# Pairing the square roots of a gated recurrence: both of two steps in the odd step, the scans one step behind

**Profiler page.** One profiled execution on the slowest core, in us unless ns is written; L12 is line 12 of the kernel. 1 busy time (PEld: TensorE's weight loads), 2 busy tenths in 40 slices (PEclk: granted clock), 3 DMA queues, 4 the chain that ended last, 5 costly groups with the idle time before them and its releaser, 6 DMA issues.

```text
span 3201.8 us, 37394 instructions; the slowest of 8 cores (3179.8 to 3201.8 us)
## 1 busy us (share of the span) xinstructions
PE 2947.3 (92%) x13870; PEld 1367.2 (43%) x14144; DVE 1238.1 (39%) x1703; ACT 968.7 (30%) x1230; POOL 138.6 (4%) x253
## 2 busy tenths in 40 slices
PE   5877998998899999999999987988899999999996
PEld 2434544444344444444443433444344444444442
DVE  2765565276521111111125485476411111111127
ACT  3864544175520010100113374375410100100114
POOL 1100000000000000000000000000000000000000
PEclk8988999999999999999999998999999999999998
DMA  9986777422554433444338733314263444444422
GB/s 147 159 147 120 140 132 133 132 80 72 87 92 79 78 72 75 79 79 77 72 65 140 157 71 89 102 66 98 42 115 71 77 79 79 75 73 77 79 40 105
DMA packets 75855, 300.46 MB, mean 94 GB/s; under 512 B 10784, under 2 KB 26272, under 8 KB 46752
## 3 DMA queue, kind: packets, MB, share of 16 engines
q0 software_dynamic: 48400, 255.97, 43.8%
q1 hardware_dynamic: 27280, 42.08, 4.3%
HBM read 503.64 MB, written 25.17 MB: 165 GB/s over the span
## 4 chain that ended last, share of the span: by engine, by line
PE 77%; ACT 7%; DVE 7%; issue 5%; DMA 3%; DVEq 0%; ACTq 0%; POOL 0%; POOLq 0%
PE pd L452 45%; PE pd L485 14%; PE pd L440 8%; PE pd L693 2%; PE pd L469 2%; PE pd L513 2%; DVE G L1170 2%; ACT xb L894 1%; DMA ring<-w_o 1%; PE pd L498 1%; DMA xb<-xpT 1%; DVE G L1171 1%; PE pd L496 1%; ACT xf L891 1%; DVE xf L1048 1%
## 5 line engine op out<-in xcount | busy, mean ns | idle before, releaser
L452 PE MATMUL pd<-xb,ring 128*128 128x512 bf16 x3514 | 771.3, 379 | 3.7
L452 PE MATMUL pd<-tb,ring 128*128 128x512 bf16 x3010 | 660.8, 379 | 3.3
L947 ACT ACTIVATE G<-pd 128x1024 f32<-128x1024 f32 (+1 forms) x152 | 134.6, 886 | 1352.1 <-PE pd L452 1275.7
L452 PEld LDWEIGHTS pd<-xb,ring 128*128 128x128 bf16 x3584 | 350.6, 98 | 422.9
L452 PEld LDWEIGHTS pd<-tb,ring 128*128 128x128 bf16 x3072 | 300.6, 98 | 362.5
L1227 DVE TENSOR_TENSOR tb<-G 128x1024 bf16<-128x1024 f32 (+1 forms) x152 | 160.3, 1057 | 708.2 <-ACT G L947 708.2
L485 PE MATMUL pd<-tb,ring 128*128 128x512 bf16 x1756 | 407.2, 382 | 10.5 <-DMA ring<-w_ff 8.6
L440 PE MATMUL pd<-xb,ring 128*128 128x512 bf16 x1495 | 353.8, 386 | 36.4 <-DMA ring<-w_in 23.1
L1130 DVE TENSOR_TENSOR xf<-xf,pd 128x512 f32<-128x512 f32 (+1 forms) x128 | 122.1, 954 | 483.8 <-PE pd L452 359.4
L485 PEld LDWEIGHTS pd<-tb,ring 128*128 128x128 bf16 x1792 | 176.3, 99 | 224.4 <-issue 16.8
L1128 DVE SCALAR_TENSOR_TENSOR xf<-xf,pd 128x512 f32<-128x512 f32 (+1 forms) x160 | 126.7, 792 | 333.2 <-PE pd L452 179.7
(11 more groups left out here) (112 smaller groups left out, 1951.0 us busy)
## 6 DMA issues: line engine op xcount, KB each, us to landing
ring<-w_ff POOLq DMA_DIRECT2D x128, 1024.0 KB, 8.5
ring<-w_in POOLq DMA_DIRECT2D x26, 1024.0 KB, 10.5
ring<-w_out POOLq DMA_DIRECT2D x16, 1024.0 KB, 10.3
xf<-xT SPq DMA_DIRECT2D x32, 512.0 KB, 14.0
ring<-ns POOLq DMA_DIRECT2D x16, 1024.0 KB, 5.1
outT<-xf SPq DMA_DIRECT2D x64, 256.0 KB, 5.8
ring<-w_k POOLq DMA_DIRECT2D x8, 1024.0 KB, 20.7
ring<-w_q POOLq DMA_DIRECT2D x8, 1024.0 KB, 15.0
```

What stands on the lines that cost most here:

```text
L452: ins = e.matmul(PD[b][:, tt * 512:(tt + 1) * 512], lhsT=ring[:, s, k * BW + off:k * BW + off + 128], rhs=src[:, k, tt * 512:(tt + 1) * 51 ...
L947: e.activation(out=out, in_=b, func=AF.Relu).then_inc(a_relu, 1)
```

**Starting point.**

| what | value |
|---|---|
| profiled execution, time | 3203.34 us |
| its span (slowest core, 6) | 3201.8 us |
| PE busy | 2947.3 us, 92% |
| VectorE (DVE) busy | 1238.1 us, 39% |
| ScalarE (ACT) busy | 968.7 us, 30% |
| chain that ended last | PE 77%, ACT 7%, DVE 7%, issue 5%, DMA 3% |
| DMA busy tenths, first eight slices of 80 us | 9 9 8 6 7 7 7 4 |
| recurrence, pass 0 and pass 1 | about 40 to 560 us and 1820 to 1966 us |
| PE busy from 137 to 176 us | 17.14 of 39.00 us, DMA share 1.05 |
| PE busy from 246 to 300 us | 41.00 of 54.00 us, DMA share 0.61 |

**Task.**

```python
xh = causal_depthwise_conv(x @ w_in_lru, conv_w, conv_b)      # width 4
r = sigmoid(xh @ w_a + b_a)                                   # block-diagonal gates
i = sigmoid(xh @ w_x + b_x)
log_a = -8.0 * r * softplus(-lam)
a = exp(log_a)
mult = sqrt(-expm1(2.0 * log_a)); mult = 1.0 at t == 0
h = associative_scan(a * h_prev + mult * i * xh)              # along the sequence
y = h * gelu(x @ w_in_gate)                                   # then, with the pooling half, @ w_out
```

**Modification.** ScalarE makes the square roots of an even step and of the odd step after it together, at the root's place in the odd step. The result no longer overwrites the first gate's tile but goes into the second gate's (`s_thi`), once VectorE has used that gate. The scan writes over the decay tile (`s_a`). VectorE's work from the root onward is split into `scan_in` and `scan_out`; an even step's comes late in the odd step, an odd step's at the head of the next even step, ahead of the convolution, and the last two follow each other at the end. Semaphores are moved to match.

```diff
...
-        def s_tha(i, n=T):
-            return sv(THA_OFF, i, 1024, 0, n)
+        def s_tha(i):
+            return sv(THA_OFF, i, 1024, 0, T)
 
         def s_a(i):
             return sv(A_OFF, i, 1024, 0, T)
 
-        def s_thi(i):
-            return sv(THI_OFF, i, 1024, 0, T)
+        def s_thi(i, n=T):
+            return sv(THI_OFF, i, 1024, 0, n)
 
         def s_qr(st, lo, n):
             return sv(Q_OFF if st % 2 == 0 else R_OFF, 0, 1040, lo, n)
@@ -800,6 +800,7 @@
             def lru(p):
 
 
+
                 n, base, off = chain(p)
                 for step in range(-2, n):
                     ahead = step + 1 - off
@@ -810,7 +811,7 @@
                         ti = step % 2
                         e.wait_ge(m_ga, i + 1)
                         if i >= 2:
-                            e.wait_ge(d_y, i - 1)
+                            e.wait_ge(a_mult, i - 1)
                         e.activation(out=s_tha(ti), in_=PD[2][:, :], func=AF.Tanh, bias=col(dp, P_HBA + j),
                                      scale=0.5).then_inc(a_ta, 1)
                         if p == 0 and 0 <= ahead < 8 and ahead % 2:
@@ -819,6 +820,8 @@
                             e.activation(out=car_p[:, 32 * g:32 * g + 32], in_=half(SB["halo", ahead // 2], 0, 32),
                                          func=AF.Copy).then_inc(a_halo, 1)
                         e.wait_ge(m_gx, i + 1)
+                        if i >= 2:
+                            e.wait_ge(d_bt, i - 1)
                         e.activation(out=s_thi(ti), in_=PD[pd_gx(p, step)][:, :], func=AF.Tanh, bias=col(dp, P_HBX + j),
                                      scale=0.5).then_inc(a_ti, 1)
                     if early:
@@ -840,13 +843,17 @@
                         i, j = base + step, head(p, step)
                         ti = step % 2
                         e.wait_ge(a_ta, i + 1)
+                        if i >= 2:
+                            e.wait_ge(d_y, i - 1)
                         e.activation(out=s_a(ti), in_=s_tha(ti), func=AF.Exp, bias=col(dp, P_CH + j),
                                      scale=col(dp, P_CH + j)).then_inc(a_exp, 1)
                         e.activation(out=s_tha(ti), in_=s_tha(ti), func=AF.Exp, bias=col(dp, P_C + j),
                                      scale=col(dp, P_C + j)).then_inc(a_exp2, 1)
-                        e.wait_ge(a_exp2, i + 1)
-                        e.activation(out=s_tha(ti), in_=s_tha(ti), func=AF.Sqrt, bias=1.0,
-                                     scale=-1.0).then_inc(a_mult, 1)
+                        for i2 in range(i - 1, i + 1) if step % 2 else ():
+                            e.wait_ge(a_exp2, i2 + 1)
+                            e.wait_ge(d_in, i2 + 1)
+                            e.activation(out=s_thi(i2 % 2), in_=s_tha(i2 % 2), func=AF.Sqrt, bias=1.0,
+                                         scale=-1.0).then_inc(a_mult, 1)
                     big_out(p, ahead, 0)
                     if 0 <= step + 1 < n:
                         i, k = base + step + 1, (step + 1) % 3
@@ -1034,13 +1041,50 @@
                 ins.then_inc(d_mix, 1)
                 kv_out(groups, 2 * h + 1)
 
+            def scan_in(p, step):
+
+                n, base, off = chain(p)
+                i, k, ti = base + step, step % 3, step % 2
+                e.wait_ge(a_mult, i + 1)
+                if p == 0 and step < 8:
+                    e.memset(s_thi(ti, 1), 1.0).then_inc(d_rst, 1)
+                    e.wait_ge(d_rst, step + 1)
+                elif p == 0 and step >= off:
+                    e.tensor_scalar(out=s_thi(ti, 1), in0=s_thi(ti, 1), scalar1=col(pp, C_FLAG),
+                                    scalar2=col(pp, C_OMF), op0=ALU.mult, op1=ALU.add).then_inc(d_rst, 1)
+                    e.wait_ge(d_rst, 8 + step - off + 1)
+                e.wait_ge(d_in, i + 1)
+                e.scalar_tensor_tensor(out=s_xc(k), in0=s_xc(k), scalar=0.5, in1=s_thi(ti),
+                                       op0=ALU.mult, op1=ALU.mult).then_inc(d_bt, 1)
+
+            def scan_out(p, step):
+
+                n, base, off = chain(p)
+                i, j, k, ti = base + step, head(p, step), step % 3, step % 2
+                e.wait_ge(a_exp, i + 1)
+                e.wait_ge(d_bt, i + 1)
+                after(d_step.up(e.tensor_tensor_scan(out=s_a(ti), data0=s_a(ti), data1=s_xc(k),
+                                                     initial=car_h[:, j:j + 1], op0=ALU.mult, op1=ALU.add)))
+                if p == 0 and 8 <= step < 16:
+                    ins = e.tensor_scalar(out=car_h[:, j:j + 1], in0=s_a(ti)[:, T - 1:T],
+                                          scalar1=col(pp, C_FLAG), scalar2=None, op0=ALU.mult)
+                else:
+                    ins = e.tensor_copy(out=car_h[:, j:j + 1], in_=s_a(ti)[:, T - 1:T])
+                if step >= off:
+                    after(d_step.up(ins))
+                    e.wait_ge(a_gate, 8 * p + step - off + 1)
+                    ins = e.tensor_tensor(out=tb[:, 8 + j, :], in0=s_a(ti), in1=tb[:, 8 + j, :], op=ALU.mult)
+                ins.then_inc(d_y, 1)
+
             def lru(p):
                 n, base, off = chain(p)
                 groups = []
                 for step in range(-2, n):
                     r = step + 2 - off
                     last, groups = groups, kv_groups(p, step)
-                    main = step >= off
+                    if step > 0 and step % 2 == 0:
+                        scan_in(p, step - 1)
+                        scan_out(p, step - 1)
                     if 0 <= step + 1 < n:
                         i, j, k = base + step + 1, head(p, step + 1), (step + 1) % 3
                         e.wait_ge(a_conv, i + 1)
@@ -1072,46 +1116,27 @@
                             e.wait_ge(d_cu, i - 7 if i < 16 else i - 1)
                         e.tensor_copy(out=s_u(k, 12, 4), in_=car_u[:, j, :]).then_inc(d_uc, 1)
                     if 0 <= step:
-                        i, j, k, ti = base + step, head(p, step), step % 3, step % 2
+                        i, k, ti = base + step, step % 3, step % 2
                         e.wait_ge(a_ti, i + 1)
-                        after(d_step.up(e.scalar_tensor_tensor(out=s_xc(k), in0=s_thi(ti), scalar=1.0, in1=s_xc(k),
-                                                               op0=ALU.add, op1=ALU.mult)))
+                        e.scalar_tensor_tensor(out=s_xc(k), in0=s_thi(ti), scalar=1.0, in1=s_xc(k),
+                                               op0=ALU.add, op1=ALU.mult).then_inc(d_in, 1)
                     if r < 0:
                         kv_out(groups, 1)
                     elif step + 1 < n:
                         kv_out(last, 6)
-                    if 0 <= step:
-                        e.wait_ge(a_mult, i + 1)
-                        if p == 0 and step < 8:
-                            e.memset(s_tha(ti, 1), 1.0).then_inc(d_rst, 1)
-                            e.wait_ge(d_rst, step + 1)
-                        elif p == 0 and main:
-                            e.tensor_scalar(out=s_tha(ti, 1), in0=s_tha(ti, 1), scalar1=col(pp, C_FLAG),
-                                            scalar2=col(pp, C_OMF), op0=ALU.mult, op1=ALU.add).then_inc(d_rst, 1)
-                            e.wait_ge(d_rst, 8 + step - off + 1)
-                        after(d_step.up(e.scalar_tensor_tensor(out=s_xc(k), in0=s_xc(k), scalar=0.5, in1=s_tha(ti),
-                                                               op0=ALU.mult, op1=ALU.mult)))
+                    if step > 0 and step % 2:
+                        scan_in(p, step - 1)
                     if r < 0:
                         kv_out(groups, 2)
                     elif step + 1 < n:
                         kv_out(last, 7)
-                    if 0 <= step:
-                        e.wait_ge(a_exp, i + 1)
-                        after(d_step.up(e.tensor_tensor_scan(out=s_tha(ti), data0=s_a(ti), data1=s_xc(k),
-                                                             initial=car_h[:, j:j + 1], op0=ALU.mult, op1=ALU.add)))
+                    if step > 0 and step % 2:
+                        scan_out(p, step - 1)
                     if r < 0:
                         kv_out(groups, 3)
-                    if 0 <= step:
-                        if p == 0 and 8 <= step < 16:
-                            ins = e.tensor_scalar(out=car_h[:, j:j + 1], in0=s_tha(ti)[:, T - 1:T],
-                                                  scalar1=col(pp, C_FLAG), scalar2=None, op0=ALU.mult)
-                        else:
-                            ins = e.tensor_copy(out=car_h[:, j:j + 1], in_=s_tha(ti)[:, T - 1:T])
-                        if main:
-                            after(d_step.up(ins))
-                            e.wait_ge(a_gate, 8 * p + step - off + 1)
-                            ins = e.tensor_tensor(out=tb[:, 8 + j, :], in0=s_tha(ti), in1=tb[:, 8 + j, :], op=ALU.mult)
-                        ins.then_inc(d_y, 1)
```

(7 more changed lines are left out.)

**Outcome.** The edit saved 0.73% of the run time.

The changed kernel's time is 0.9927 of the kernel before (95% interval 0.9904 to 0.9951), 23 us of 3201.54; timed again later it is 0.9925 (0.9886 to 0.9964). Ratios and times here leave out executions in which one die ran disturbed, at a lower clock; where only one or two were left, their times are given without an interval, and the trace with the table loads put back, which is of such an execution, is read only in stretches and on cores that show no lower clock than the other traces. The profiled execution took 3184.59 us, its slowest core (3) 3183.1 us.

What follows compares the result with a forecast made beforehand. TensorE, stopping for ScalarE, was taken to bound pass 1's recurrence; transfers, then nearly full ScalarE and VectorE, pass 0. Pass 1 gains 10 less 3 us, pass 0 gains 2 and loses 2: 7 us faster, 3194 us, range 3179 to 3209.

Steps and rivals of the forecast that it cites:

- Pass 1, gain: In pass 1's recurrence, TensorE's waits for the first gate's tanh and for the bf16 copy shrink, 10 us together.
- 3 us back: In pass 1's odd steps the second root waits for a VectorE product behind the convolution, delaying the copy: 3 us lost.
- 2 us lost: In pass 0's light steps, the odd step's term and scan precede the even step's convolution; with the later second root, 2 us lost.
- perhaps 2 us: In pass 0, the main steps were to gain perhaps 2 us.
- Before 176 us transfers bound pass 0: In pass 0 before 176 us, transfers set the time, so no gain was expected there.
- The strongest way to a slower kernel: In pass 0's twelve even steps, about 2 us of delay each holds up convolution and next gates: 3216 us; slower 0.20.

**Why the prediction had the direction right and a third of the size.**

Forecast: 7 us faster, from 7 in pass 1 and nothing in pass 0, with the largest single chance (0.41) on a change within 0.3%. Measured: 23 us or 0.7%, 12 us of them in the recurrence of pass 1 and 9 in pass 0 from step 9 on; the remaining 2 us are less than the waits for transfers differ from run to run. That the median time, 3181.28 us, still lies in the stated range of 3179 to 3209, near its low end, is owed to the width of the range and not to the sum. Of the 16 us that the sum missed, some 5 lie in pass 1, 7 in the main steps of pass 0 (14 on, in which TensorE also makes the gate and pooling projections) and 2 in the light steps before them; the last 2 are not placed.

- **The main cause is the table loads that pairing saves.** With one tiny square root in each even step, which brings both loads of a pair back and leaves everything else, the kernel took 3194.97 us, 10 below the old kernel (3205.23 on that chip) instead of 23: 13 of the 23 us. It is a single time, but the stages bear it out: 7.2 us in pass 1 (152.0 for 144.8, on every core) and some 5 in pass 0 (356.1, on four cores, for 350.8, where kernels with the same code in pass 0 lay between 349.3 and 350.9). Of both together the tiny roots themselves, 0.2 us in each of 16 pairs, can be 3 us at most. VectorE's new order alone, with a root in each step as before, was worth 6.4 us. What is left, some 4 us by subtraction (23 - 13 - 6.4), would be the root that leaves the even steps; that is argued, for no run isolates it.
- **Pass 1, gain: right.** The prediction took 5 us off TensorE's wait for the first gate's tanh and 5 off its wait for the copy. They fell by 4.3 us (11.4 to 7.1) and 5.6 (11.6 to 6.0). A wait of 1.7 us of the pool matmuls for VectorE went too, unforeseen.
- **Pass 1, "3 us back": wrong.** The second root of a pair waits for a VectorE product behind the convolution, and the prediction let the copy and the gates pay for it. ScalarE does stand idle 25.6 us over pass 0, but when the roots were put in the first gate's tile and waited for nothing, pass 1 took 145.1 us, as with the wait (144.8 and 144.9). In an odd step of the changed kernel the copy ended at 1888.2 us and the gate that reads it ran at 1889.27, behind the input projection: the wait filled slack.
- **Light steps of pass 0, "2 us lost": mis-sized.** The prediction let the odd step's term (the gated input times the root) and scan hold up the even step's convolution on VectorE. They do: the time from the first tap of step 1 to that of step 2 grew from 11.3 to 13.2 us, as foreseen. But the odd steps give it back, 11.4 to 9.7 us from step 0 to step 1, their tanh having no load ahead of it. From step 9 to step 14 it took 80.6 us before and 80.9 after.
- **Main steps of pass 0, "perhaps 2 us": the step that failed.** They gave 9.4 us. The prediction sized them without a row. 5.5 us came in step 14 alone, where a copy from PSUM stood behind term and scan on VectorE, and TensorE waited 7.95 us for it, now 3.66; 3.9 of them come with VectorE's order alone (18.6 us from step 14 to 15, 22.5 before). The rest is mostly the tanh load again: TensorE's wait for the first tanh in these steps fell from 6.5 us in five waits to 1.4 in one, and with the loads put back it was 6.5 us in five waits again.
- **"Before 176 us transfers bound pass 0": right.** With VectorE's order but a root in each step, step 8 started 7 us later than in the old kernel, and step 9 at 187.8 us, where the two kernels with the old code in pass 0 had 184.5 and 188.8. The strongest way to a slower kernel, a delay of 2 us in all twelve even steps, did not come about for two reasons: the odd steps give the delay back, and delays of the first steps end in the same wait for the transfer of `w_o`, the attention's output weights (17.0 us there, 19.9 in the old kernel).
- **Given back.** In the last step of pass 0 the kv copies now come faster than their staging tiles are stored: VectorE waited up to 11.7 us for stores on four of eight cores and TensorE's pool matmuls up to 10.9, against 0.4 before. On the four cores without that wait the stage from this step to the output projection took 28.7 us, against 35.2 before; over all eight it took 33.6. The stage from the output projection of pass 0 to the recurrence of pass 1 was 3 to 5 us shorter in both profiles of the change, but also 4.8 us shorter with a root in each step; TensorE's waits for `w_ff` in it lay between 1.9 and 9.1 us from core to core. Why it is shorter stays open.

The Trainium skill's page "ScalarE: Activation LUTs", section "What ACT_TABLE_LOAD costs", gives 1283 ns for a load and another 1380 ns of drain, some 2.66 us a switch. The load is 1283 ns here too; no drain shows: in step 5 of pass 1 of the changed kernel the second exp ends at 1915.44 us, the load runs from 1915.45 to 1916.73 and the root starts at 1916.75. By the page's figure, an estimate, two switches in each of four pairs would cost pass 1 up to 21 us; putting them back cost 7.2. The same page's section "Table sets: the hidden batching unit" says to group calls by set and that exp and tanh share one; the traces agree, with no load between a step's tanh and exp but in steps that follow a GELU, four in pass 0 and the first of pass 1.

**What to carry to other kernels.**

Look for the function that forces a table switch inside a loop, and batch it over two iterations even if its consumers must then run one iteration behind: here that cut the recurrence's loads from two a step to two a pair and was worth more than half of the gain, although ScalarE was busy 30% of the span. Read the price of such a load from the waits of the engine that sets the end, stage by stage; and when work is moved later in a queue, list what stood behind it, for a 0.7 us PSUM copy freed from behind a scan was worth more in one step than all the light steps together. A new wait on an engine with slack, such as 25 us here, is no cost until a consumer is shown to pay for it.

**What was not expected of the hardware.**

TensorE's granted clock fell to its lower level in the last step of pass 1, while TensorE stood still for 8.44 us (6.04 in the changed kernel), on all eight cores of both kernels. The stretches of the kernel before, core 6: window and length in us, busy time and count of PE, PEld, DVE, ACT and POOL, granted clock, DMA share, GB/s.

```profile
1940.00:1949.00 9.00, 7.36 (x35) 3.26 (x34) 4.72 (x6) 5.38 (x6) 0.00 (x0) 1.00 0.55 107
1949.00:1958.00 9.00, 0.56 (x3) 0.14 (x2) 6.02 (x7) 7.90 (x8) 0.53 (x1) 0.69 0.63 117
1958.00:1971.00 13.00, 5.54 (x12) 0.96 (x10) 6.58 (x8) 6.87 (x8) 0.00 (x0) 0.50 0.00 0
```

And of the kernel after, core 3:

```profile
1934.00:1940.00 6.00, 0.11 (x1) 0.00 (x0) 4.91 (x7) 5.56 (x6) 0.53 (x1) 0.69 0.81 142
1940.00:1950.30 10.30, 5.60 (x13) 1.31 (x14) 2.70 (x3) 5.70 (x7) 0.00 (x0) 0.50 0.09 19
```

At 0.50, which is 1.2 GHz, a gate's two matmuls take 1.01 us instead of 0.59, so a wait there costs more than its length. The change shortened the wait and did not avoid the drop. On the three cores of the changed kernel with the highest mean clock over the recurrence of pass 1, 0.975, it took 0.6 us less than on the other five, at 0.952 to 0.958; the 12 us of that stage are those of the waits, 11.6 us less. The stores of 64 staging tiles also differ more between cores than expected: in the same execution of the changed kernel VectorE waited 11.7 us for them on core 4 and not at all on core 5.
